# A streaming encoder layer on eight cores: the mixers' swap of activations in a block, with the order of values, squares and sample work changed

## The chip, the cores and the metric

One Trainium2 chip; all 8 cores run the same program, each on one of the eight prompt streams and two of the sixteen sample streams. The metric is the device time of the slowest core in microseconds.

## The reference

One encoder layer over 4096 prompt rows and 32 sample rows per core, width 1024, bf16 matmuls:

```
x = x + 1/2 * post1(SwiGLU_1(pre1(x)))                         # F1, d_ff 2816
h = pre2(x); [q|k|v|u|gv|ga|gb] = h @ w_in                     # M, the mixer
    A  = sink_attention(q, k, v, rel_bias)                     # window of 128 + own chunk of 64
    B  = gelu(u) * (W_s @ layer_norm(gelu(gv)) + b_s)          # chunks of 128 positions
    m  = sigmoid(ga) * (A @ w_branch_attn) + sigmoid(gb) * (B @ w_branch_gmlp)
x = x + post2(m @ w_out)
x = x + 1/2 * post3(SwiGLU_2(pre3(x)))                         # F2
```

pre and post are RMS norms with gains. The outputs are x, the last keys and values, the sample's new keys and values and its layer-normed gv rows.

## The kernel before

The prompt is cut into eight tiles of 512 rows. The program runs F1 over all eight tiles, then the mixer over all, then F2 over all: 24 stages. Tile 0 carries the 32 sample rows too. Two tiles of x fit in the core's memory (`xbuf`, by parity of the tile), so between stages the finished tile is stored to `xsc` and the next one of the same parity is loaded ("the swap"). All weights pass through a ring of six slots of 512 KB. In the mixer, `window()` gives every engine the same order of events: S are the score groups (16, or 24 with the sample), P the products of probabilities and values, Q, GV, GA, GB, U parts of the input projection, LN the layer norm, GT the spatial gate, BA the attention branch, and GTS the sample's gate. The probabilities of a group are exponentials in `Pb`, transposed by a DMA into `PT`, then multiplied with the values. SyncE issues the weight loads, the swap and the transposes from one queue, in order.

Of the kernel before, what the change touches and what calls it, by code (L numbers as in the profile page):

```python
# [8 lines left out]
F32 = mybir.dt.float32  # L9
# [5 lines left out]
D = 1024  # L15
# [16 lines left out]
SEMS += ["tr%d" % s for s in range(5)] + ["pt%d" % s for s in range(4)] + ["at0", "at1", "xl0", "xl1", "xm0", "xm1", "lnS", "xs"]  # L32
# [117 lines left out]
def window(samp):  # L150

    n = 24 if samp else 16
    out = [("Q", 0), ("Q", 1), ("Q", 2), ("Q", 3), ("S", 0), ("Q", 4), ("Q", 5), ("S", 1), ("Q", 6), ("Q", 7), ("S", 2)]
    fill = []
    for half in range(2):
        fill += [("GV", 4 * half + tt) for tt in range(4)] + ([("GVS", half)] if samp else [])
    fill += [("GA", c) for c in range(8)] + [("GB", c) for c in range(8)]
    per = len(fill) / (n - 3)  # L160
    spent = 0
    for i in range(3, n):
        while fill and (spent < per * (i - 2) - 0.3 or i == n - 1):
            spent += 1
            out.append(fill.pop(0))
        out.append(("S", i))
        if samp and i >= 5:
            out.append(("P", i - 5))
        elif i % 2 and i >= 5:
            out += [("P", i - 5), ("P", i - 4)]  # L170
    if samp:
        out += [("U", 0), ("P", n - 5), ("U", 1), ("GE", 0), ("P", n - 4), ("U", 2), ("P", n - 3), ("U", 3), ("LN", 0),
                ("P", n - 2), ("U", 4), ("U", 5), ("P", n - 1), ("LN", 1), ("U", 6), ("U", 7), ("LN", 2)]
    else:
        out += [("U", 0), ("U", 1), ("GE", 0), ("U", 2), ("P", n - 4), ("P", n - 3), ("U", 3), ("U", 4), ("LN", 0), ("U", 5),
                ("P", n - 2), ("P", n - 1), ("LN", 1), ("U", 6), ("U", 7), ("LN", 2)]
    out += [("BA", 0), ("BA", 1), ("BA", 2), ("BA", 3), ("GT", 0), ("GT", 1), ("BA", 4), ("GT", 2), ("GT", 3), ("BA", 5),
            ("GT", 4), ("GT", 5), ("BA", 6), ("GT", 6), ("GT", 7), ("BA", 7)]
    return out + ([("GTS", 0)] if samp else [])
# [8 lines left out]
def build_program(known=None):  # L188
# [42 lines left out]
    with ExitStack() as es:  # L231
# [65 lines left out]
        lngS, lnbS = postD[0:32, 0:1024], postD[0:32, 1024:2048]  # L297
# [3 lines left out]
        Pbx = stmp[:, 2, :].bitcast(BF16).rearrange("p (h n) -> p h n", h=4)  # L301
        PTx = stmp[:, 3, :].bitcast(BF16).rearrange("p (c q) -> p c q", c=8)
# [78 lines left out]

        def carry_of(k):
            return max(i for i in range(k) if SCHED[i].ph == "M")
# [13 lines left out]
        def npt(k):  # L397
            return 3 if SCHED[k].samp else 4

        def pt_buf(k, i):  # L400
            s = i % npt(k)
            return PT[:, s] if s < 3 else PTx

        def p_buf(k, i):
            s = i % npt(k)
            return Pb[:, s] if s < 3 else Pbx
# [71 lines left out]
        def tensor_program(e):  # L478
# [150 lines left out]

            def scores(k, i):  # L630
                gr = group(k, i)
                Q, g, s, lo = gr["Q"], gr["g"], gr["s"], gr["lo"]
                set0 = ((i + 1) % 2) * 2
                if i == 0:
                    w.wait_ge("kcopy", k)
                    w.wait_ge("vcopy", k)
                    if SCHED[k].last:
                        w.wait_ge("krows", k)
                    if not SCHED[k].first:
                        w.wait_ge("carry", carry_of(k))  # L640
                elif i == 1:
                    begin(k, 0)
                    begin(k, 1)
                    if SCHED[k].samp:
                        w.wait_ge("kvS", k)
                else:
                    w.wait_ge("expo", k, i - 2)
                w.wait_ge("qcopy", k, 2 * g + 1)
                if s is not None:
                    w.wait_ge("qcS", k)  # L650
                    w.wait_ge("ld", "end")
                for c in (2 * g, 2 * g + 1):
                    for kh in range(2):
                        r = slice(kh * 64, (kh + 1) * 64)
                        o = bank(k, set0 + kh)[0:Q, (c % 2) * 256:(c % 2 + 1) * 256]
                        if s is None:
                            q0 = gr["qb"] * 128
                            ins = e.matmul(out=o[:, lo:256], lhsT=qT[r, c, q0:q0 + 128], rhs=kT[r, q0 + lo:q0 + 256],  # L658
                                           start=True, stop=True)
                        else:  # L660
                            e.matmul(out=o[:, 0:128], lhsT=qTS[r, c, s * 16:(s + 1) * 16], rhs=kTc[r, s, :], start=True, stop=True)
                            ins = e.matmul(out=o[:, 128:144], lhsT=qTS[r, c, s * 16:(s + 1) * 16],
                                           rhs=kTS[r, s * 16:(s + 1) * 16], start=True, stop=True)
                ins.then_inc(S["score"], up("score", k, i))
# [30 lines left out]
            def mixer(k):  # L695
# [32 lines left out]
                for kind, c in window(st.samp):  # L728
# [14 lines left out]
                    elif kind == "GTS":  # L743
                        w.wait_ge("vnS", k)
                        w.wait_ge("ugelu", k, "S")
                        for cc in range(8):
                            ins = e.matmul(out=bank(k, 5)[:, 256 + cc * 32:288 + cc * 32], lhsT=hbS[:, cc * 128:(cc + 1) * 128],
                                           rhs=wsTs[:, cc // 2, :], start=True, stop=True)
# [16 lines left out]
                    elif kind == "BA":  # L765
# [11 lines left out]
                        fm_group(k, slot, c % 2, AT, ba_banks(k)[c % nb]).then_inc(S["ba"], up("ba", k, c))  # L777
                    elif kind in FILLS:
# [21 lines left out]
                if st.samp:  # L800
                    w.wait_ge("gmS", k)
                    for c in range(8):
                        fm_sample(k, piece(k, BA + c // 2), c % 2, ATS, 5, c * 32).then_inc(S["sx"], up("sx", k, "ba", c))
                for c in range(8):
# [9 lines left out]
                    ins.then_inc(S["bg"], up("bg", k, c))  # L814
                    if st.samp:
                        fm_sample(k, slot, c % 2, gmS, 5, 256 + c * 32).then_inc(S["sx"], up("sx", k, "bg", c))
# [46 lines left out]
        def scalar_program(e):  # L863
# [54 lines left out]
            def ffn(k):  # L918
                st = SCHED[k]
                more = k + 1 < len(SCHED)  # L920
                for j in range(11):
                    if more and j == (9 if swapped(k + 1) else 6):
                        for n in range(SCHED[k + 1].n):
                            prenorm_sq(k + 1, n, junk)
                    if more and j == (10 if swapped(k + 1) else 8):
                        prenorm_scale(k + 1)
                    for fc in (2 * j, 2 * j + 1):
                        w.wait_ge("gate", k, fc)
                        if fc >= 2:
                            w.wait_ge("act", k, fc - 2)  # L930
                        e.activation(out=sgt[:, fc % 2, :], in_=bank(k, (fc % 2) * 2), func=AF.Silu).then_inc(  # L931
                            S["silu"], up("silu", k, fc))
                        if st.samp and fc in (7, 15, 21):
                            bb, n = fc // 8, (BATCHES[fc // 8][1] - BATCHES[fc // 8][0]) * 32
                            w.wait_ge("sx", k, "u", fc)
                            if bb:
                                w.wait_ge("actS", k, bb - 1)
                            e.activation(out=sgS[:, 0:n], in_=bank(k, 4 + bb % 2)[:, 0:n], func=AF.Silu).then_inc(
                                S["siluS"], up("siluS", k, bb))
                post_sq(k)  # L940

            def exps(k, i):
# [4 lines left out]
                if i >= npt(k):  # L947
                    w.wait_ge("pt%d" % (i % npt(k)), k, i - npt(k))
                elif i == 3 and SCHED[k - 1].samp:
                    w.wait_ge("xd", k - 1, "S")  # L950
# [96 lines left out]
        def vector_program(e):  # L1047
# [122 lines left out]
            def ffn(k):  # L1170
                st = SCHED[k]
                more = k + 1 < len(SCHED)
                for j in range(11):
                    if k == 0 and 7 <= j < 10:
                        init(j - 7)
                    if more and j == (9 if swapped(k + 1) else 6):
                        prenorm_rstd(k + 1)
                    for fc in (2 * j, 2 * j + 1):
# [10 lines left out]
                        if st.samp and fc in (7, 15, 21):  # L1189
# [6 lines left out]
                                S["actS"], up("actS", k, bb))  # L1196
                if more:
# [87 lines left out]
            def gv_norm(k):  # L1285
# [11 lines left out]
                w.wait_ge("nw", ("ln", k), 11)  # L1297
                if st.samp:
# [9 lines left out]
                for tt in range(3):  # L1308
                    e.tensor_scalar(out=vn[:, tt, :], in0=gvbuf[:, tt, :], scalar1=mv5[:, tt, 0:1], scalar2=rln[:, tt:tt + 1],
                                    op0=ALU.subtract, op1=ALU.mult).then_inc(S["vn"], up("vn", k, tt))  # L1310

            def mixer(k):
# [19 lines left out]
                for kind, c in window(st.samp):  # L1332
# [21 lines left out]
                    elif kind == "GTS":  # L1354
# [4 lines left out]
                        w.wait_ge("gm", k, 7)  # L1359
                        s8 = stmp[:, 0, 0:256].rearrange("p (c t) -> p c t", c=8)  # L1360
                        e.tensor_tensor(out=s8, in0=bank(k, 5)[:, 256:512].rearrange("p (c t) -> p c t", c=8),
# [55 lines left out]
        def gpsimd_program(e):  # L1417
# [10 lines left out]
            def mixer(k):  # L1428
                st = SCHED[k]
                for kind, c in window(st.samp):  # L1430
# [5 lines left out]
                    if (kind, c) == ("LN", 2):  # L1436
                        w.wait_ge("nw", ("ln", k), 11)
                        if st.samp:
                            w.wait_ge("vnS", k, 2)
# [69 lines left out]
        def sync_program(e):  # L1509
# [132 lines left out]
            def mixer(k):  # L1642
# [7 lines left out]
                if st.samp:  # L1650
                    for u in (0, 1):
                        w.wait_ge("xd", k - 1, u)
                    e.dma_start(out=lngS, in_=lng.to_broadcast([32, D])).then_inc(S["lnS"], up("lnS", 0, by=16))
                    e.dma_start(out=lnbS, in_=lnb.to_broadcast([32, D])).then_inc(S["lnS"], up("lnS", by=16))
                base = {"Q": QQ, "GA": GA, "GB": GB, "U": UU, "BA": BA}
                for kind, c in window(st.samp):
                    if kind == "S" and c < 4:
                        swap_out(k - 1, c)
                    elif kind == "S" and c < 8:
                        swap_in(k - 1, c - 4)  # L1660
# [16 lines left out]
                    elif kind == "P" and c % 4 == 3:  # L1677
                        A_transpose(k, c // 4)
                    p = -1
# [85 lines left out]
```

## Time and profile before

| | before |
|---|---|
| timed runs, us | 3358.53 and 3555.1, median 3456.82 |
| the profiled execution's own time, us | 3204.75 |
| its span (slowest core), us | 3203.2 |
| spans of the eight cores, us | 3183.2 to 3203.2 |
| granted TensorE clock, eight cores | 0.978 to 0.981 |

Lines of the profile's page: busy time and share of the span by engine, then tenths of busy time in 40 equal slices of the span.

```profile
PE 2974.2 (93%) x16050; PEld 1357.9 (42%) x16050; DVE 1384.3 (43%) x2469; ACT 1002.4 (31%) x2014; POOL 388.9 (12%) x421
PE   3788999999999987998999989999999999999997
DVE  1213322322322475777676766777332232332322
ACT  2201221221222361636354453644312212212211
PEclk9889999999999998999999999999999999999999
DMA  9999788788788675979989797988765556675753
```

PE is TensorE, DVE VectorE, ACT ScalarE, SPq SyncE's queue. F1 fills the first third of the span, the mixers the middle (about 1090 to 2240 us, the one with the sample first, until about 1300 us), F2 the rest.

### The profile page before, as it was taken

What the parts mean: (1) busy time and instruction counts of PE and PEld (TensorE: products, weight loads), DVE (VectorE), ACT (ScalarE), POOL (GpSimd) and SP (SyncE); (2) the same over time, 40 slices, a digit from 0 to 9 for tenths busy, and PEclk for the clock granted to TensorE, in tenths of its full rate; (3) what the DMA queues carried; (4) which work ended last, traced back from release to release, by engine and by line L of the source; (5) the groups of instructions that cost most, each with busy time, mean ns of one, the idle gap of its engine ahead of it and who ended that gap; (6) DMA issues with size and microseconds to landing.
All of it is one profiled execution on the core that took longest, in us unless ns stands there. A gap on an engine that the chain in (4) does not pass through costs nothing.

```text
span 3203.2 us, 48195 instructions; the slowest of 8 cores (3183.2 to 3203.2 us)
## 1 busy us (share of the span) xinstructions
PE 2974.2 (93%) x16050; PEld 1357.9 (42%) x16050; DVE 1384.3 (43%) x2469; ACT 1002.4 (31%) x2014; POOL 388.9 (12%) x421
## 2 busy tenths in 40 slices
PE   3788999999999987998999989999999999999997
PEld 1333444444444443444444434444444544444443
DVE  1213322322322475777676766777332232332322
ACT  2201221221222361636354453644312212212211
POOL 1101000000000013131231413134000000000000
PEclk9889999999999998999999999999999999999999
DMA  9999788788788675979989797988765556675753
GB/s 165 201 199 235 179 233 219 176 236 217 184 230 228 180 169 115 251 183 238 204 207 235 188 245 184 244 194 182 188 210 175 185 165 198 204 216 165 213 188 112
DMA packets 523343, 635.74 MB, mean 198 GB/s; under 512 B 312752, under 2 KB 398368, under 8 KB 523104
## 3 DMA queue, kind: packets, MB, share of 16 engines
q1 hardware_dynamic: 414640, 549.17, 62.4%
q0 software_dynamic: 108464, 83.50, 17.3%
q8 instruction: 136, 2.23, 0.3%
q14 instruction: 103, 0.84, 0.1%
HBM read 552.95 MB, written 98.49 MB: 203 GB/s over the span
## 4 chain that ended last, share of the span: by engine, by line
PE 73%; DMA 8%; SPq 5%; DVE 5%; issue 3%; ACT 2%; POOL 2%; DVEq 0%; ACTq 0%; POOLq 0%
PE ps L539 42%; PE ps L598 19%; PE ps L847 4%; PE ps L812 3%; DMA xbuf<-xp 2%; SPq L1630 2%; PE ps L761 1%; DMA PT<-Pb 1%; DMA ring<-f1u 1%; ACT Pb L893 1%; SPq L1621 1%; POOL bufABC L1445 1%; PE ps L687 1%; POOL bufD L1440 1%; PE ps L658 1%
## 5 line engine op out<-in xcount | busy, mean ns | idle before, releaser
L539 PE MATMUL ps<-hT,ring 128*128 128x512 bf16 x7744 | 1736.8, 382 | 111.0 <-DVE hT L1094 45.2
L539 PEld LDWEIGHTS ps<-hT,ring 128*128 128x128 bf16 x7744 | 744.2, 98 | 1005.8 <-issue 159.6
L598 PE MATMUL ps<-ring,bufABC 128*128 128x512 bf16 x2816 | 615.9, 380 | 0.0
L1183 DVE TENSOR_TENSOR bufABC<-ps,sgt 128x512 bf16<-128x512 f32 x352 | 242.0, 691 | 812.9 <-PE ps L539 759.3
L931 ACT ACTIVATE sgt<-ps 128x512 f32<-128x512 f32 x352 | 208.1, 595 | 908.5 <-PE ps L539 908.1
L598 PEld LDWEIGHTS ps<-ring,bufABC 128*128 128x128 bf16 x2816 | 274.0, 98 | 338.5 <-issue 12.7
L914 ACT ACTIVATE Pb<-ps 128x512 bf16<-128x512 f32 (+1 forms) x198 | 118.2, 597 | 828.3 <-PE ps L598 573.6
L1214 DVE TENSOR_TENSOR ps<-ps,biasT 128x1024 f32<-128x1024 f32 (+2 forms) x136 | 161.3, 1186 | 98.2 <-PE ps L658 93.4
L1111 DVE TENSOR_TENSOR bufD<-ps,gb 128x512 f32<-128x512 f32 x64 | 44.3, 692 | 348.2 <-ACT Pb L914 346.8
L955 ACT ACTIVATE Pb<-ps,negm 128x256 bf16<-128x256 f32 (+2 forms) x432 | 164.6, 469 | 12.1 <-DVE negm L1219 10.2
L1216 DVE TENSOR_REDUCE smax<-ps 128x4 f32<-128x1024 f32 (+2 forms) x136 | 160.6, 1181 | 14.0
L1094 DVE TENSOR_TENSOR hT<-hT,gcol 128x1024 bf16<-128x1024 bf16 x96 | 119.3, 1295 | 64.1 <-DMA hT<-gvbuf 64.0
L539 PE MATMUL ps<-bufABC,ring 128*128 128x512 bf16 x512 | 121.0, 388 | 23.0 <-DMA bufABC<-obuf 11.7
L900 ACT ACTIVATE gvbuf<-xbuf,rstd 128x1024 bf16<-128x1024 f32 x96 | 102.3, 1136 | 100.4 <-POOL bufD L1440 78.3
L761 PE MATMUL ps<-ring,hT 128*128 128x512 bf16 x512 | 124.0, 397 | 0.7
L812 PE MATMUL ps<-bufABC,ring 128*128 128x512 bf16 x512 | 114.5, 380 | 2.7 <-POOL bufABC L1445 2.7
L847 PE MATMUL ps<-ring,bufD 128*128 128x512 bf16 x512 | 112.9, 380 | 0.0
L1434 POOL TENSOR_SCALAR hT<-sgt 128x512 bf16<-128x512 f32 x64 | 39.7, 620 | 585.6 <-ACT sgt L1007 585.6
L1461 POOL DMA_DIRECT2D yp<-xbuf x32 | 17.2, 536 | 756.3 <-DVE xbuf L1129 756.0
L1007 ACT ACTIVATE sgt<-ps 128x512 f32<-128x512 f32 x128 | 77.0, 603 | 76.6 <-PE ps L539 75.2
L1488 POOL DMA_DIRECT2D wsc<-win x33 | 27.5, 903 | 502.4 <-PE ps L539 502.4
L539 PEld LDWEIGHTS ps<-bufABC,ring 128*128 128x128 bf16 x512 | 48.7, 99 | 80.5 <-issue 31.8
(176 smaller groups left out, 1936.5 us busy)
## 6 DMA issues: line engine op xcount, KB each, us to landing
ring<-wsc SPq DMA_DIRECT2D x759, 512.0 KB, 5.1
xsc<-xbuf SPq DMA_DIRECT2D x56, 512.0 KB, 10.4
wsc<-ring SPq DMA_DIRECT2D x33, 512.0 KB, 8.4
xbuf<-xsc SPq DMA_DIRECT2D x32, 512.0 KB, 7.7
yp<-xbuf POOLq DMA_DIRECT2D x32, 512.0 KB, 7.2
xbuf<-xp SPq DMA_DIRECT2D x28, 512.0 KB, 11.7
xbuf<-xsc POOLq DMA_DIRECT2D x6, 2048.0 KB, 12.2
wsc<-win POOLq DMA_DIRECT2D x17, 512.0 KB, 15.9
```

Source lines behind the costliest of these rows:

```text
L539: ins = e.matmul(out=bank(k, b), lhsT=ring[:, slot, kc * 256 + lc * 128:kc * 256 + (lc + 1) * 128], rhs=rhs[:, kc, :], start=(kc == 0), st ...
L598: ins = e.matmul(out=bank(k, b)[0:rows(u), :], lhsT=lhsT, rhs=ring[:, sd, at + i * 512:at + (i + 1) * 512], start=(fc == 0), stop=(fc == 21))
L761: ins = e.matmul(out=bank(k, b)[0:P, :], lhsT=lhs[:, kc, :], rhs=ring[:, slot, kcl * 512:(kcl + 1) * 512], start=(kc == 0), stop=(kc == 7))
L812: ins = e.matmul(out=bank(k, 6 + c % 2), lhsT=ring[:, slot, kc * 256 + (c % 2) * 128:kc * 256 + (c % 2 + 1) * 128], rhs=gmT[:, kc, :], sta ...
L847: ins = e.matmul(out=bank(k, b)[0:rows(u), :], lhsT=lhsT, rhs=ring[:, slot, kcl * 512:(kcl + 1) * 512], start=(kc == 0), stop=(kc == 7))
L914: e.activation(out=junk[0:rows(u), 0:512], in_=bank(k, post_bank(half, u))[0:rows(u), :], func=AF.Square, scale=1.0 / 32 if st.ph == "M" e ...
L931: e.activation(out=sgt[:, fc % 2, :], in_=bank(k, (fc % 2) * 2), func=AF.Silu).then_inc(S["silu"], up("silu", k, fc))
L955: ins = e.activation(out=p_buf(k, i)[0:Q, kh * 2 + e2, lo:n], in_=bank(k, set0 + kh)[0:Q, e2 * 256 + lo:e2 * 256 + n], func=AF.Exp, bias=n ...
L1094: e.tensor_tensor(out=h, in0=h, in1=gcol[:, gi, :].unsqueeze(2).to_broadcast([128, 8, P]), op=ALU.mult).then_inc(S["hT"], up("hT", k, u))
L1183: e.tensor_tensor(out=act[:, fc, :], in0=bank(k, (fc % 2) * 2 + 1), in1=sgt[:, fc % 2, :], op=ALU.mult).then_inc(S["act"], up("act", k, fc))
L1214: e.tensor_tensor(out=s4, in0=s4, in1=b4, op=ALU.add).then_inc(S["neg"], up("neg", k, i, 0))
L1216: e.tensor_reduce(out=smax[0:Q, :].rearrange("p (k e) -> p k e", k=2), in_=s4, axis=mybir.AxisListType.X, op=ALU.max, negate=True).then_in ...
```

## The change

SyncE's mixer program issues the four stores of the swap together at the last q projection ahead of the first scores (they stood with score groups 0 to 3), and the four loads with score groups 2 to 5 (they stood with 4 to 7). In mixers without the sample, a fifth buffer for `Pb` and `PT` is taken from `stmp`, and each pair of values is placed one score group later. In F1 stages whose successor works on a swapped tile, the squares of the next pre-norm stand one each behind the last SiLUs instead of in a block, and the scaling behind the last SiLU; in all other FFN stages the squares stand at j = 6 and the scaling at j = 8 (they stood at 9 and 10 where the tile was swapped). In the mixer with the sample, the sample's gate product, its attention branch and its layer norm rows change place, their bank and their scratch buffers.

```diff
@@ window(samp) @@
         if samp and i >= 5:
             out.append(("P", i - 5))
-        elif i % 2 and i >= 5:
-            out += [("P", i - 5), ("P", i - 4)]
+        elif not samp and i % 2 == 0 and i >= 6:
+            out += [("P", i - 6), ("P", i - 5)]
     if samp:
-        out += [("U", 0), ("P", n - 5), ("U", 1), ("GE", 0), ("P", n - 4), ("U", 2), ("P", n - 3), ("U", 3), ("LN", 0),
-                ("P", n - 2), ("U", 4), ("U", 5), ("P", n - 1), ("LN", 1), ("U", 6), ("U", 7), ("LN", 2)]
+        out += [("U", 0), ("P", n - 5), ("U", 1), ("GE", 0), ("P", n - 4), ("U", 2), ("P", n - 3), ("U", 3), ("P", n - 2),
+                ("U", 4), ("LN", 0), ("P", n - 1), ("U", 5), ("LN", 1), ("U", 6), ("U", 7), ("BA", 0), ("BA", 1), ("LN", 2),
+                ("BA", 2), ("BA", 3), ("BAS", 0), ("GT", 0), ("GT", 1), ("BA", 4), ("GT", 2), ("GT", 3), ("BA", 5), ("GTS", 0)]
     else:
-        out += [("U", 0), ("U", 1), ("GE", 0), ("U", 2), ("P", n - 4), ("P", n - 3), ("U", 3), ("U", 4), ("LN", 0), ("U", 5),
-                ("P", n - 2), ("P", n - 1), ("LN", 1), ("U", 6), ("U", 7), ("LN", 2)]
-    out += [("BA", 0), ("BA", 1), ("BA", 2), ("BA", 3), ("GT", 0), ("GT", 1), ("BA", 4), ("GT", 2), ("GT", 3), ("BA", 5),
-            ("GT", 4), ("GT", 5), ("BA", 6), ("GT", 6), ("GT", 7), ("BA", 7)]
-    return out + ([("GTS", 0)] if samp else [])
+        out += [("U", 0), ("P", n - 6), ("P", n - 5), ("U", 1), ("GE", 0), ("U", 2), ("P", n - 4), ("P", n - 3), ("U", 3),
+                ("U", 4), ("P", n - 2), ("P", n - 1), ("LN", 0), ("U", 5), ("LN", 1), ("U", 6), ("U", 7), ("LN", 2), ("BA", 0),
+                ("BA", 1), ("BA", 2), ("BA", 3), ("GT", 0), ("GT", 1), ("BA", 4), ("GT", 2), ("GT", 3), ("BA", 5)]
+    return out + [("GT", 4), ("GT", 5), ("BA", 6), ("GT", 6), ("GT", 7), ("BA", 7)]
@@ buffers @@
-            return 3 if SCHED[k].samp else 4
+            return 3 if SCHED[k].samp else 5
@@ tensor: mixer @@
+                        if st.samp and c >= 4:
+                            ba_sample(k, c)
+                    elif kind == "BAS":
+                        w.wait_ge("ugelu", k, "S")
+                        for cc in range(4):
+                            ba_sample(k, cc)
...
-                if st.samp:
-                    w.wait_ge("gmS", k)
-                    for c in range(8):
-                        fm_sample(k, piece(k, BA + c // 2), c % 2, ATS, 5, c * 32).then_inc(S["sx"], up("sx", k, "ba", c))
                 for c in range(8):
...
+                    if st.samp and c == 0:
+                        w.wait_ge("gmS", k)
@@ scalar: ffn (late(k): the tile of k is swapped and stage k - 1 is an F1) @@
-                    if more and j == (9 if swapped(k + 1) else 6):
+                    if more and not late(k + 1) and j == 6:
                         for n in range(SCHED[k + 1].n):
                             prenorm_sq(k + 1, n, junk)
-                    if more and j == (10 if swapped(k + 1) else 8):
+                    if more and not late(k + 1) and j == 8:
                         prenorm_scale(k + 1)
...
+                        if more and late(k + 1) and fc >= 22 - SCHED[k + 1].n:
+                            prenorm_sq(k + 1, fc - 22 + SCHED[k + 1].n, junk)
...
+                if more and late(k + 1):
+                    prenorm_scale(k + 1)
                 post_sq(k)
@@ sync: mixer @@
-                    if kind == "S" and c < 4:
-                        swap_out(k - 1, c)
-                    elif kind == "S" and c < 8:
-                        swap_in(k - 1, c - 4)
+                    if (kind, c) == ("Q", 3):
+                        for u in range(4):
+                            swap_out(k - 1, u)
+                    elif kind == "S" and 2 <= c < 6:
+                        swap_in(k - 1, c - 2)
```

## Rows read from the trace of the kernel before

**Rows 1.** TensorE's waits, whole span: line, releaser: total us, times, longest us.

```profile
PE ps L687 <- DMA PT<-Pb: 23.7, 8, 8.0
PE ps L539 <- ACT sgt L931: 15.7, 6, 3.6
PE ps L539 <- DMA bufABC<-obuf: 11.7, 7, 2.8
PE ps L539 <- DVE hT L1374: 11.3, 1, 11.3
PE ps L687 <- DVE obuf L1244: 10.7, 11, 1.8
PE ps L687 <- DMA stmp<-stmp: 6.1, 5, 2.2
```

**Rows 2.** DMA issues on the page: count, KB each, us from issue to landing.

```profile
ring<-wsc SPq DMA_DIRECT2D x759, 512.0 KB, 5.1
xsc<-xbuf SPq DMA_DIRECT2D x56, 512.0 KB, 10.4
```

More of the change, by code:

```diff
@@ L31 @@
 SEMS += ["ring%d" % s for s in range(NSLOT)] + ["conv%d" % s for s in range(NCONV)]
-SEMS += ["tr%d" % s for s in range(5)] + ["pt%d" % s for s in range(4)] + ["at0", "at1", "xl0", "xl1", "xm0", "xm1", "lnS", "xs"]
+SEMS += ["tr%d" % s for s in range(5)] + ["pt%d" % s for s in range(5)] + ["at0", "at1", "xl0", "xl1", "xm0", "xm1", "lnS", "xs"]
 SEMS += ["xi%d" % s for s in range(4)] + ["xw%d" % s for s in range(4)] + ["wb%d" % s for s in range(NSLOT)] + ["rc%d" % s for s in range(NSLOT)]
@@ L296, in build_program @@
         obuf = sb("obuf", [128, 2, 16, 64], BF16)
-        lngS, lnbS = postD[0:32, 0:1024], postD[0:32, 1024:2048]
+        lngS = Pb[0:32, 1:3, :, :].rearrange("p a b c -> p (a b c)").bitcast(F32)
+        lnbS = PT[0:32, 0:2, :, :].rearrange("p a b c -> p (a b c)").bitcast(F32)
         stmp = sb("stmp", [128, 4, 512], F32)
@@ L300, in build_program @@
         gvS_o = postS = stmp[0:32, 2:4, :].rearrange("p a b -> p (a b)")
-        Pbx = stmp[:, 2, :].bitcast(BF16).rearrange("p (h n) -> p h n", h=4)
-        PTx = stmp[:, 3, :].bitcast(BF16).rearrange("p (c q) -> p c q", c=8)
+        Pbx = [stmp[:, b, :].bitcast(BF16).rearrange("p (h n) -> p h n", h=4) for b in (2, 0)]
+        PTx = [stmp[:, b, :].bitcast(BF16).rearrange("p (c q) -> p c q", c=8) for b in (3, 1)]
         sgt = sb("sgt", [128, 2, 512], F32)
@@ L380, in swapped, with late @@
             return p is not None and SCHED[p].t != SCHED[k].t
+        def late(k):
+            return swapped(k) and SCHED[k - 1].ph == "F1"
         def carry_of(k):
@@ L397, in npt @@
         def npt(k):
-            return 3 if SCHED[k].samp else 4
+            return 3 if SCHED[k].samp else 5
         def pt_buf(k, i):
             s = i % npt(k)
-            return PT[:, s] if s < 3 else PTx
+            return PT[:, s] if s < 3 else PTx[s - 3]
         def p_buf(k, i):
             s = i % npt(k)
-            return Pb[:, s] if s < 3 else Pbx
+            return Pb[:, s] if s < 3 else Pbx[s - 3]
         def u_bank(c):
@@ L628, in down_bank, with ba_sample @@
                         w.wait_ge("ym", k, 0, "S")
+            def ba_sample(k, c):
+                fm_sample(k, piece(k, BA + c // 2), c % 2, ATS, 5, c * 32).then_inc(S["sx"], up("sx", k, "ba", c))
             def scores(k, i):
@@ L744, in mixer @@
                         w.wait_ge("vnS", k)
-                        w.wait_ge("ugelu", k, "S")
+                        w.wait_ge("norm", k, n - 1)
                         for cc in range(8):
-                            ins = e.matmul(out=bank(k, 5)[:, 256 + cc * 32:288 + cc * 32], lhsT=hbS[:, cc * 128:(cc + 1) * 128],
+                            ins = e.matmul(out=bank(k, 4)[:, cc * 32:32 + cc * 32], lhsT=hbS[:, cc * 128:(cc + 1) * 128],
                                            rhs=wsTs[:, cc // 2, :], start=True, stop=True)
@@ L948, in exps @@
                     w.wait_ge("pt%d" % (i % npt(k)), k, i - npt(k))
-                elif i == 3 and SCHED[k - 1].samp:
+                elif i >= 3 and SCHED[k - 1].samp:
                     w.wait_ge("xd", k - 1, "S")
@@ L1175, in ffn @@
                         init(j - 7)
-                    if more and j == (9 if swapped(k + 1) else 6):
+                    if more and not late(k + 1) and j == 6:
                         prenorm_rstd(k + 1)
@@ L1196, in ffn @@
                                 S["actS"], up("actS", k, bb))
+                if more and late(k + 1):
+                    prenorm_rstd(k + 1)
                 if more:
@@ L1297, in gv_norm @@
                 w.wait_ge("nw", ("ln", k), 11)
+                for tt in range(3):
+                    e.tensor_scalar(out=vn[:, tt, :], in0=gvbuf[:, tt, :], scalar1=mv5[:, tt, 0:1], scalar2=rln[:, tt:tt + 1],
+                                    op0=ALU.subtract, op1=ALU.mult).then_inc(S["vn"], up("vn", k, tt))
                 if st.samp:
@@ L1307, in gv_norm @@
                     w.wait_ge("vnS", k, 2)
-                for tt in range(3):
-                    e.tensor_scalar(out=vn[:, tt, :], in0=gvbuf[:, tt, :], scalar1=mv5[:, tt, 0:1], scalar2=rln[:, tt:tt + 1],
-                                    op0=ALU.subtract, op1=ALU.mult).then_inc(S["vn"], up("vn", k, tt))
             def mixer(k):
@@ L1358, in mixer @@
                         w.wait_ge("gatS", k)
-                        w.wait_ge("gm", k, 7)
-                        s8 = stmp[:, 0, 0:256].rearrange("p (c t) -> p c t", c=8)
-                        e.tensor_tensor(out=s8, in0=bank(k, 5)[:, 256:512].rearrange("p (c t) -> p c t", c=8),
+                        w.wait_ge("gmS", k, 0)
+                        s8 = sgS[:, 0:256].rearrange("p (c t) -> p c t", c=8)
+                        e.tensor_tensor(out=s8, in0=bank(k, 4)[:, 0:256].rearrange("p (c t) -> p c t", c=8),
                                         in1=lgcol[:, :].unsqueeze(2).to_broadcast([128, 8, 32]), op=ALU.mult).then_inc(
@@ L1437, in mixer @@
                         w.wait_ge("nw", ("ln", k), 11)
-                        if st.samp:
-                            w.wait_ge("vnS", k, 2)
                         e.tensor_scalar(out=vn[:, 3, :], in0=gvbuf[:, 3, :], scalar1=mv5[:, 3, 0:1], scalar2=rln[:, 3:4],
@@ L1649, in mixer @@
                     i += 1
[L1650 to L1654, printed above, removed]
                 base = {"Q": QQ, "GA": GA, "GB": GB, "U": UU, "BA": BA}
                 for kind, c in window(st.samp):
-                    if kind == "S" and c < 4:
-                        swap_out(k - 1, c)
-                    elif kind == "S" and c < 8:
-                        swap_in(k - 1, c - 4)
+                    if (kind, c) == ("Q", 3):
[3 more added lines that the diff above has]
+                        swap_in(k - 1, c - 2)
                     if (kind, c) == ("S", 1):
@@ L1678, in mixer @@
                         A_transpose(k, c // 4)
+                        if st.samp and c == n - 1:
+                            for i2 in range(n - 3, n):
+                                w.wait_ge("pv", k, i2)
+                            e.dma_start(out=lngS, in_=lng.to_broadcast([32, D])).then_inc(S["lnS"], up("lnS", 0, by=16))
+                            e.dma_start(out=lnbS, in_=lnb.to_broadcast([32, D])).then_inc(S["lnS"], up("lnS", by=16))
                     p = -1
```

## The prediction

> TensorE bounds the kernel: it is busy for 93% of the 3203.2 us span, so the change can only win back its idle time.
>
> In the eight mixers the edit bears on TensorE's waits for transposed probabilities: 23.7 us for PT and 6.1 us for its extra buffer [rows 1]. The values move one score group later, a fifth buffer allows it, and the swap traffic is issued before most transposes instead of between them. I take 22 us of the 29.8 us away. The last transpose of the attention result (11.7 us) keeps about its place, because the values now end a little earlier at best: 2 us.
>
> In the seven F1 stages that are followed by a swapped tile, a block of four squares delays SiLU and TensorE waits 15.7 us [rows 1]. Placed singly after the last SiLUs they cost perhaps 4 us: 12 us gained. The scaling comes some 7 us later, still well inside the down projection of about 39 us.
>
> In the mixer with the sample rows, the branch product waits 11.3 us behind the layer norm's chain, and the serial values wait 10.7 us [rows 1]. Moving the sample's part behind the prompt rows should give 8 us.
>
> Against that, four stores in a block are 2 MB, each 10.4 us to landing, ahead of weight loads of 5.1 us [rows 2]; six ring slots cover about 20 us of work, so I charge 1 us a mixer, 8 us in all.
>
> Sum: 22 + 2 + 12 + 8 - 8 = 36 us, 1.1% of the span.
>
> The strongest way to the other side: the block of stores holds back the weights and first transposes by 10 us in each mixer, and F2's earlier squares wait for their tile; the gain is gone and 50 us come on top, 3510 us on the scale of the timed runs.
>
> The two timed runs lie 6% apart (3358.53 and 3555.1 us) and the profiled execution took 3204.75 us, so the range is wide through the measurement and not through the change. Predicted: 3456.82 less 1.1%, 3418 us, range 3160 to 3490 us; faster by over 2% 0.17, within 2% 0.74, slower by over 2% 0.09.

## The result, and the profile after

| | before | after |
|---|---|---|
| median of all timed runs, us | 3383.66 (10 runs) | 3186.5 (11 runs) |
| lowest and highest, us | 3205.62, 3637.66 | 3175.89, 3460.23 |
| the profiled execution's own time, us | 3204.75 | 3186.75 |
| ratio of the times, 95% interval | | 0.9921 [0.9905, 0.9937] |

The two medians can't be compared: most runs of before, and three of after, fell into executions in which whole dies run at a lower clock, and the ratio leaves these out. The change is a gain of 0.8%, some 25 us.

Lines of the profile's page of after (about 2% of the matmul records of this core are missing):

```profile
PE 2958.4 (93%) x15739; PEld 1361.4 (43%) x16050; DVE 1384.0 (43%) x2469; ACT 1001.5 (31%) x2014; POOL 388.7 (12%) x421
PE   3789999999999889999998989999999999999997
DVE  1213323323332566766766666776332322332322
ACT  2211222222122452544536263544222212212211
PEclk9899999999999999999999999999999999999999
```

TensorE's waits over the whole span of after, the same view as [rows 1], on the slowest core:

```profile
PE ps L749 <- DVE bufD L1318: 22.5, 23, 2.1
PE ps L696 <- DMA PT<-Pb: 21.4, 6, 8.1
...
PE ps L749 <- POOL bufD L1457: 9.0, 8, 1.3
PE ps L696 <- DMA stmp<-stmp: 6.6, 4, 3.2
...
PE ps L544 <- DVE hT L1393: 3.7, 1, 3.7
```

The wait for SiLU (15.7 us in [rows 1]) is gone, and that for the sample's part (11.3 us) is down to 3.7 us. The wait for transposed probabilities is nearly what it was: 21.4 + 6.6 against 23.7 + 6.1 us. On top stands one that has grown: the spatial gate (L749) waits 22.5 us for VectorE's layer norm output and 9.0 us for GpSimd's quarter of it. The same two waits before:

```profile
PE ps L740 <- POOL bufD L1440: 5.6, 6, 1.1
...
PE ps L740 <- DVE bufD L1309: 0.2, 1, 0.2
```

Where the time moved is seen by stretch. Busy time of each engine in a stretch, then granted clock, DMA share and GB/s: before, then after; the first row of each is the seven F1 stages with tiles 1 to 7, the second the seven mixers without the sample.

```profile
241.50:1090.50 849.00, 818.52 (x3714) 366.13 (x3713) 246.37 (x447) 191.91 (x355) 37.00 (x45) 0.98 0.84 211
1284.90:2251.40 966.50, 907.86 (x5442) 416.90 (x5441) 692.08 (x1171) 474.38 (x1002) 263.57 (x261) 0.98 0.92 213
```

```profile
236.50:1052.30 815.80, 804.18 (x3640) 365.15 (x3713) 247.66 (x446) 191.82 (x354) 36.90 (x45) 0.99 0.87 219
1242.10:2229.50 987.40, 915.26 (x5337) 421.35 (x5441) 688.68 (x1170) 473.96 (x1002) 263.37 (x261) 0.97 0.91 209
```

F1 is 33 us shorter, the mixers are 21 us longer on these cores. The mean over the eight cores, worked out from the traces, stage ends taken at the last square of the post-norm; the last column sums TensorE's waits of over 0.15 us:

| stretch | before, us | after, us | TensorE's waits before, after, us |
|---|---|---|---|
| F1, tile 0 | 235.6 | 232.1 | 84.5, 81.7 |
| F1, tiles 1 to 7 | 849.6 | 816.6 | 32.4, 8.3 |
| mixer with the sample | 195.1 | 190.0 | 30.5, 25.6 |
| seven other mixers | 960.2 | 973.4 | 50.7, 56.0 |
| F2 and the end | 951.8 | 952.7 | 1.5, 2.2 |

The 3.5 us of tile 0 in F1 are not read as gained: its time lay between 229.6 and 235.6 us in the profiles of all kernels here. F1 with tiles 1 to 7 gained more than its waits fell (33.0 against 24.1 us), and the seven mixers lost more than theirs rose (13.2 against 5.3 us). The rest is TensorE's lower clock: the mean granted clock went from 0.984 to 0.995 in F1 and from 0.986 to 0.977 in the mixers.

### The profile page after: what moved, and what is told of

It is laid out like the page before. It is cut to its first block, busy times and chain, and to the rows that moved or that the text cites. A ratio compares the mean times of both kernels' runs of the same rounds, so it can differ in the third digit from the quotient of the medians.

```text
span 3185.2 us, 47872 instructions; the slowest of 8 cores (3131.4 to 3185.2 us)
## 1 busy us (share of the span) xinstructions
PE 2958.4 (93%) x15739; PEld 1361.4 (43%) x16050; DVE 1384.0 (43%) x2469; ACT 1001.5 (31%) x2014; POOL 388.7 (12%) x421
## 4 chain that ended last, share of the span: by engine, by line
PE 74%; SPq 7%; DMA 7%; DVE 5%; issue 3%; POOL 2%; ACT 1%; DVEq 0%; ACTq 0%; POOLq 0%
PE ps L544 44%; PE ps L603 19%; PE ps L860 4%; PE ps L823 3%; SPq L1647 2%; SPq L1638 1%; DMA PT<-Pb 1%; PE ps L770 1%; DVE bnst L1298 1%; POOL bufD L1457 1%; DMA stmp<-stmp 1%; DMA ring<-f1u 1%; POOL bufABC L1462 1%; PE ps L696 1%; DMA ring<-wsc 1%
## 5 line engine op out<-in xcount | busy, mean ns | idle before, releaser
L544 PE MATMUL ps<-hT,ring 128*128 128x512 bf16 x7536 | 1718.0, 382 | 94.5 <-DVE hT L1111 44.3
L972 ACT ACTIVATE Pb<-ps,negm 128x256 bf16<-128x256 f32 (+2 forms) x376 | 142.0, 464 | 4.0 <-DVE negm L1238 3.9
L913 ACT ACTIVATE gvbuf<-xbuf,rstd 128x1024 bf16<-128x1024 f32 x96 | 102.2, 1136 | 114.0 <-POOL bufD L1457 90.4
L544 PE MATMUL ps<-bufABC,ring 128*128 128x512 bf16 x496 | 128.8, 410 | 7.0 <-DVE hT L1393 3.7
L770 PE MATMUL ps<-ring,hT 128*128 128x512 bf16 x502 | 115.0, 379 | 2.5 <-issue 1.0
L823 PE MATMUL ps<-bufABC,ring 128*128 128x512 bf16 x502 | 113.5, 379 | 2.2 <-POOL bufABC L1462 1.3
L1024 ACT ACTIVATE sgt<-ps 128x512 f32<-128x512 f32 x128 | 77.1, 602 | 108.5 <-PE ps L544 106.8
L1478 POOL DMA_DIRECT2D yp<-xbuf x32 | 17.1, 535 | 761.9 <-DVE xbuf L1146 761.9
```

Of the source, the lines that this page charges most:

```text
L544: ins = e.matmul(out=bank(k, b), lhsT=ring[:, slot, kc * 256 + lc * 128:kc * 256 + (lc + 1) * 128], rhs=rhs[:, kc, :], start=(kc == 0), st ...
L770: ins = e.matmul(out=bank(k, b)[0:P, :], lhsT=lhs[:, kc, :], rhs=ring[:, slot, kcl * 512:(kcl + 1) * 512], start=(kc == 0), stop=(kc == 7))
L823: ins = e.matmul(out=bank(k, 6 + c % 2), lhsT=ring[:, slot, kc * 256 + (c % 2) * 128:kc * 256 + (c % 2 + 1) * 128], rhs=gmT[:, kc, :], sta ...
L972: ins = e.activation(out=p_buf(k, i)[0:Q, kh * 2 + e2, lo:n], in_=bank(k, set0 + kh)[0:Q, e2 * 256 + lo:e2 * 256 + n], func=AF.Exp, bias=n ...
```

## What held back F1, read from the traces

ScalarE in an F1 stage of before, in order of time (start, duration, what; in brackets the idle time before it and what ended it):

```profile
561.17 1.06 ACT L893 ACTIVATE Pb<-xbuf 128x1024 bf16<-128x1024 f32 x1 [6.01 <-DMA xbuf<-xp]
...
565.95 1.07 ACT L931 ACTIVATE sgt<-ps 128x512 f32<-128x512 f32 x2
```

TensorE in the same microseconds:

```profile
559.65 3.40 PE L539 MATMUL ps<-hT,ring 128*128 128x512 bf16 x15
566.67 2.52 PE L539 MATMUL ps<-hT,ring 128*128 128x512 bf16 x8 [3.62 <-ACT sgt L931]
570.41 5.89 PE L539 MATMUL ps<-hT,ring 128*128 128x512 bf16 x17 [1.22 <-DVE bufABC L1183]
```

and the stretches around it, columns as above:

```profile
552.00:560.00 8.00, 8.00 (x39) 3.63 (x37) 1.38 (x2) 0.60 (x1) 0.43 (x1) 1.00 1.05 254
...
568.00:575.00 7.00, 5.78 (x15) 1.81 (x14) 2.69 (x9) 4.75 (x5) 0.00 (x0) 0.53 0.09 21
575.00:583.00 8.00, 8.00 (x39) 3.63 (x37) 1.19 (x3) 0.60 (x1) 0.00 (x0) 1.00 0.84 135
```

ScalarE stood 6.01 us at the first square, because the swapped tile had not landed, then ran four squares in 4.8 us, and two SiLUs were behind them; neither overtook the squares. VectorE stood too, at the reciprocal root that follows the squares, and the products of SiLU were behind that:

```profile
566.42 0.17 DVE L1082 TENSOR_SCALAR nwv<-var 128x4 f32<-128x4 f32 x1 [9.48 <-ACT Pb L893]
...
569.57 1.29 DVE L1183 TENSOR_TENSOR bufABC<-ps,sgt 128x512 bf16<-128x512 f32 x2
```

Both SiLUs were done by 567.0 us, but their products started at 569.57 us, right behind the root. TensorE ran dry for 3.62 us (SiLU) and 1.22 us (product), and right behind that the granted clock is 0.53: nearly all of those 7 us at 1.2 GHz, before it is back at 2.4 GHz. So this stage lost more than its idle time. The Trainium skill, "TensorE: Matmul & The Clock Gate", section "HAM oscillation — how this bites in real kernels", describes waits for data inside a matmul loop that leave the next matmuls at the lower clock; this trace agrees, with 0.53 behind the gap. Not every pair of gaps did so: in the stage of tile 6 on this core, with gaps of 0.75 and 1.85 us, the granted clock stayed 1.00.

How much of the wait at the block's head did TensorE feel? In the stages of tiles 2 to 6 its wait for SiLU was the head's wait less 2.4 us, in 36 of the 40 stages of the eight cores: 6.01 and 3.62 us, 5.43 and 3.04, 3.13 and 0.75 on this core, 7.26 and 4.87 on core 5. In the stage of tile 1 the head waited 1.1 to 2.2 us and TensorE didn't wait for SiLU on any core. So the block of four squares had room by itself, with 2.4 us to spare. In the last stage, with a fifth square for the sample rows, 1.4 us were to spare.

The same stage work after the change: the wait for the load (2.27 us) falls into the slack between two SiLUs.

```profile
545.17 0.60 ACT L944 ACTIVATE sgt<-ps 128x512 f32<-128x512 f32 x1 [2.86 <-PE ps L544]
548.04 1.06 ACT L906 ACTIVATE Pb<-xbuf 128x1024 bf16<-128x1024 f32 x1 [2.27 <-DMA xbuf<-xp]
```

## The experiments

**The squares one by one, alone.** The kernel before, with only this:

```diff
-                    if more and j == (9 if swapped(k + 1) else 6):
+                    if more and not late(k + 1) and j == (9 if swapped(k + 1) else 6):
...
+                        if more and late(k + 1) and fc >= 22 - SCHED[k + 1].n:
+                            prenorm_sq(k + 1, fc - 22 + SCHED[k + 1].n, junk)
```

and scaling and reciprocal root moved behind the last SiLU for these stages.

> The kernel before with one part of the change alone: in the seven F1 stages with a swapped successor the squares stand one behind each of the last four SiLUs and the scaling behind the last one. Theory (the whole gain of the change is made in these stages, idle time plus the lower clock that follows it): F1 stages 1 to 7 fall from 850 to about 817 us, ratio to before 0.990, which is faster than the whole change. Rival (only the 17 us of waits for SiLU are gained, the rest comes from the mixers): ratio 0.995.

Measured: ratio 0.9883 [0.9795, 0.997]. The interval alone doesn't part 0.990 from 0.995; the stretch does. F1 of tiles 1 to 7:

```profile
232.20:1046.80 814.60, 806.29 (x3714) 364.94 (x3713) 247.25 (x447) 191.69 (x354) 36.90 (x45) 1.00 0.86 220
```

814.6 us, where before had 849.0. (Four of the eight cores ran these stages at the full clock, in 811.5 to 819.6 us. The row is of one of them, and nothing else of this profile is read.) The whole of the F1 gain comes from this part.

**The squares as a block, but later.** The same kernel with the four squares together behind SiLU 20:

```diff
-                        if more and late(k + 1) and fc >= 22 - SCHED[k + 1].n:
-                            prenorm_sq(k + 1, fc - 22 + SCHED[k + 1].n, junk)
+                        if more and late(k + 1) and fc == 20:
+                            for n in range(SCHED[k + 1].n):
+                                prenorm_sq(k + 1, n, junk)
```

> The kernel before with the squares in F1 kept as one block of four, but placed behind SiLU 20 instead of ahead of SiLU 18, the scaling behind the last SiLU. Theory (ScalarE stood still at the head of the block for the tile's load, 5 to 6 us, and that plus the block of 4.8 us held back SiLU; the block alone fits): at least 28 of the 33 us stay gained, ratio 0.990 to 0.991. Rival (the block's own 4.8 us are what TensorE waits for): most of the gain is lost, ratio 0.996 to 1.0, with waits for SiLU still over 10 us in F1.

Measured: ratio 0.9911 [0.9861, 0.9961]. ScalarE in F1, and the stretch of the seven stages:

```profile
552.66 0.60 ACT L935 ACTIVATE sgt<-ps 128x512 f32<-128x512 f32 x1 [2.58 <-PE ps L543]
553.15 1.05 ACT L897 ACTIVATE Pb<-xbuf 128x1024 bf16<-128x1024 f32 x1
...
557.92 0.58 ACT L935 ACTIVATE sgt<-ps 128x512 f32<-128x512 f32 x1
```

```profile
236.40:1053.40 817.00, 809.03 (x3714) 365.52 (x3713) 247.43 (x447) 193.16 (x355) 36.87 (x45) 0.99 0.85 219
```

The block still takes 4.8 us, but doesn't wait at its head, and no wait for SiLU is left in F1 on any core. This run alone doesn't clear the block at its old place: behind SiLU 20 only one more SiLU follows, and the reciprocal root has moved as well. F2 of the kernel before does. There the block stood ahead of SiLU 18, as in F1, with its tile already there:

```profile
2547.41 1.05 ACT L893 ACTIVATE Pb<-xbuf 128x1024 bf16<-128x1024 f32 x1
...
2552.18 0.58 ACT L931 ACTIVATE sgt<-ps 128x512 f32<-128x512 f32 x1
```

F2 shows no wait of TensorE for SiLU on any core, and its stages without sample rows take 114.0 us. So the block's length wasn't the cost; its wait for the tile, with SiLUs and the root behind it, was. How the gain divides between the moved squares and the moved root was not measured: TensorE's waits of before were 17.2 us for SiLU and 5.7 us for the products behind the root (mean of eight cores).

**The statistics ahead of the last values.** The whole change, with one slot of the seven mixers moved back:

```diff
-                ("U", 4), ("P", n - 2), ("P", n - 1), ("LN", 0), ("U", 5), ("LN", 1),
+                ("U", 4), ("LN", 0), ("P", n - 2), ("P", n - 1), ("U", 5), ("LN", 1),
```

> The whole change, but in the seven mixers without the sample the first slot of layer norm statistics stands ahead of the last pair of values, as it did before. Theory (the mixers lost 13 us because the statistics moved behind the last normalisation and the spatial gate waits for the chain that they start, 25 us of waits at the gate): the chain starts about 3 us earlier, the mixers win back 10 to 15 us, ratio to before 0.988. Rival (the loss comes from the swap traffic in a block, or from the lag of the values): mixers stay at 973 us, ratio 0.992.

Measured: ratio 0.9828 [0.9759, 0.9896]. The seven mixers, and the waits in them:

```profile
1245.90:2195.50 949.60, 902.34 (x5442) 414.06 (x5441) 690.57 (x1171) 474.10 (x1002) 263.31 (x261) 0.99 0.94 217
```

```profile
PE ps L696 <- DMA PT<-Pb: 18.8, 6, 7.7
PE ps L749 <- POOL bufD L1457: 7.1, 7, 1.1
...
PE ps L749 <- DVE bufD L1318: 0.7, 3, 0.3
```

The gate's wait for VectorE is 0.7 us, where the same stretch of after had 18.6:

```profile
PE ps L749 <- DVE bufD L1318: 18.6, 20, 1.5
```

The rivals, block and lag of the values, are both still in this kernel, and the loss is gone. The mixers took 943.1 us against 973.4 (mean of eight cores): 30 us came back where 10 to 15 were expected. TensorE's waits account for 15 of them (56.0 to 41.1 us); the rest came with the clock, 0.977 to 0.994.

**The swap spread out again.** The whole change, with stores at score groups 0 to 3 and loads at 4 to 7, as before.

> The whole change, but the mixers' swap is issued as before: stores with score groups 0 to 3, loads with groups 4 to 7. Theory (layer norm slot): the block is worth little either way, ratio to before 0.992 within 0.002. Rival (the block of stores slows the mixers by contention): the 13 us come back, ratio 0.988. If the block helped the scores, the ratio is 0.994 or more and the first score groups end later than 71.4 us into the stage.

Measured: ratio 0.9877 [0.9811, 0.9942]; the seven mixers of the slowest core:

```profile
1241.10:2208.50 967.40, 911.09 (x5337) 420.52 (x5441) 688.52 (x1171) 474.82 (x1002) 263.83 (x261) 0.97 0.90 212
```

The ratio lies at the rival's value, and its interval holds both, so this run alone decides nothing. The late slot's wait at the gate is still there: 17.1 us for VectorE. As the rival had it, 12 of the 13 us came back in the mixers (961.5 us, mean of eight cores, against 973.4); the waits for transposed probabilities were 12.0 us where they were 19.3.

**The whole change again, unedited**, since the mixers of before's code had taken 960 us in one profile and 948 us in another (that with the late block of squares).

> The whole change once more, unedited, to stand beside the other runs: the mixers of the kernel before took 960 us in its own profile and 948 us in the run with the late block of squares, so parts can only be compared within like conditions. Theory (the statistics' slot behind the last values costs the mixers about 25 us, swap block nearly neutral): mixers 960 to 975 us, ratio to before 0.990 to 0.993. Rival (the slot costs little, and the 943 us with the slot ahead came from quieter memory traffic): mixers 945 to 955 us, ratio 0.985 or less.

Measured: ratio 0.9888 [0.9856, 0.992], where the first time it was 0.9921 [0.9905, 0.9937]; so ratios from different rounds are not to be read to a third of a per cent. The mixers took 970.2 us (mean of eight cores), within what the theory gave, and the new wait of the gate is there again:

```profile
PE ps L749 <- DVE bufD L1318: 17.1, 19, 1.5
```

**Both edits: statistics ahead of the last values, and the swap spread.**

> The whole change with both edits: statistics ahead of the last pair of values, and the swap issued as before (stores with score groups 0 to 3, loads with 4 to 7). With the run that has the swap in a block and this slot, with the whole change and with the run that has the swap spread and the late slot, this makes four corners. Theory (slot alone counts): mixers 935 to 945 us, the same as with the block, ratio 0.982 to 0.984. Rival (the swap in a block costs the mixers some 8 to 12 us through later transposes, as 962 against 973 us of two runs with the late slot would have it): mixers near 932 us, ratio 0.980 or less, and the last score group ends about 2 us earlier in a stage than with the block.

Measured: ratio 0.9813 [0.9765, 0.9861]; in the same rounds the unedited change had 0.9888. All four runs took 3144 to 3170 us, the three fastest of the four unedited ones 3176 to 3182 us.

```profile
1248.10:2192.20 944.10, 895.14 (x5337) 414.50 (x5441) 690.10 (x1171) 474.52 (x1002) 263.67 (x261) 0.99 0.94 218
```

The four corners, seven mixers, mean of eight cores in us:

| | swap in a block | swap spread |
|---|---|---|
| statistics behind the last values | 973.4 and 970.2 | 961.5 |
| statistics ahead of them | 943.1 | 941.6 |

The slot is worth 20 to 30 us: 27 and 30 with the block, 20 with the swap spread. The block costs 9 to 12 us with the late slot and 1.5 us with the early one, each from single profiles, and equal mixer code has differed by 13 us between profiles; the block's own effect is therefore not settled. The waits for transposed probabilities don't settle it either: with the late slot 19.3 and 16.6 us with the block and 12.0 us spread, with the early slot 17.4 and 17.5 us. The last score group ended 71.2 to 71.4 us into a mixer with the block, and 69.4 and 70.3 us with the swap spread.

How the slot works, in means over eight cores and seven mixers, us from the stage's start:

| | before | after | statistics ahead, swap in a block |
|---|---|---|---|
| last score group's scores end | 73.0 | 71.4 | 71.3 |
| first statistics start | 81.6 | 83.7 | 79.6 |
| last values normalised | 86.4 | 83.8 | 84.2 |
| last statistics end | 89.3 | 90.1 | 87.1 |
| VectorE starts the layer norm's output | 94.0 | 94.8 | 91.8 |
| first and last part of the gate | 97.7, 106.5 | 95.8, 108.5 | 94.8, 104.1 |

After the change TensorE reaches the gate 1.9 us earlier than before, but the layer norm's output starts 0.8 us later. So TensorE stands inside the gate, and its last part ends 2.0 us later than before: 14 us over seven mixers. With the statistics ahead of the last values the output starts 3.0 us earlier than after, and the gate's last part ends 4.4 us earlier.

VectorE in one mixer of after, then TensorE at the gate there:

```profile
1333.85 3.06 DVE L1318 TENSOR_SCALAR bufD<-gvbuf,mv,rstd 128x1024 bf16<-128x1024 f32 x3
1334.82 0.22 PE L749 MATMUL ps<-wsT,bufD 128*128 128x128 bf16 x1 [1.37 <-DVE bufD L1318]
1336.34 0.22 PE L749 MATMUL ps<-wsT,bufD 128*128 128x128 bf16 x1 [1.30 <-DVE bufD L1318]
1337.06 0.22 PE L749 MATMUL ps<-wsT,bufD 128*128 128x128 bf16 x1 [0.51 <-DVE bufD L1318]
1338.38 0.69 PE L749 MATMUL ps<-wsT,bufD 128*128 128x128 bf16 x5 [1.10 <-POOL bufD L1457]
1338.87 3.62 PE L544 MATMUL ps<-bufABC,ring 128*128 128x512 bf16 x8
...
1348.12 1.89 PE L544 MATMUL ps<-bufABC,ring 128*128 128x512 bf16 x8
```

TensorE takes one matmul for each quarter that VectorE hands over. The eight matmuls of 128x512 behind it take 3.62 us; the same eight behind a later gate part take 1.89 us. That is the lower clock again, at half speed.

## Why the prediction was right in direction and wrong in size

The forecast was 3418 us, 1.1% under the median of two timed runs; the measured median was 3186.5 us and the ratio 0.9921 [0.9905, 0.9937], a gain of 0.8%. The change is faster because F1 gained 33 us and the mixer with the sample 5 us, while the seven other mixers gave back 13 us. F1 gained because the next tile's squares no longer stand waiting for their load ahead of SiLUs that TensorE needs: with this part alone the seven F1 stages took 811.5 to 819.6 us on the four cores that ran them at the full clock, where the cores of before took 843.7 to 858.5. The mixers lost because the layer norm's first statistics came to stand behind the last pair of values on VectorE: with that one slot moved back the seven mixers took 943.1 us against 973.4.

That the sum of 36 us came near the 25 us measured is luck: two of its terms were wrong and their errors offset each other. F1, put at 12 us, gave 33. The seven mixers, put at 24 us of gain less 7 us for the stores, lost 13. And both rested on the premise that the change can only win back TensorE's idle time. Of the 33 us about 9 were not idle time, and of the 13 us about 8, but matmuls at the lower clock. Point by point:

- **The level, wrong.** The step took 1.1% off 3456.82 us, the median of the two timed runs at hand. Both (3358.53 and 3555.1 us) lay 5 to 11% above the profiled execution at 3204.75 us, and the four fastest runs of before took 3205.6 to 3209.5 us. 1.1% off 3204.75 would have been 3170 us, 0.5% under the measured median.
- **F1, right place, too small.** The forecast took 12 us out of 15.7 us of waits for SiLU, blaming a block of four squares. The seven stages fell from 849.6 to 816.6 us. Two things were left out. VectorE's products waited as well, behind the reciprocal root that waits for the squares (4.8 us of TensorE's waits on the slowest core, 5.7 as the mean of the cores); and behind gaps the clock stood at 1.2 GHz (0.53 granted in the 7 us behind gaps of 3.62 and 1.22 us). That second part is about 9 of the 33 us: the waits fell from 32.4 to 8.3 us, and 33.0 less 24.1 is 8.9. The block's length was also not the reason. ScalarE had stood up to 7.9 us at its head for the swapped tile's load, and TensorE's wait for SiLU was that time less 2.4 us in 36 of 40 stages. In the second pass of feed-forward stages (F2), with the same block at the same place but its tile there, TensorE never waited for SiLU. Kept as a block of 4.8 us but placed behind SiLU 20, with the reciprocal root behind the last SiLU, it left 817.0 us and no wait for SiLU, ratio 0.9911 [0.9861, 0.9961].
- **The seven mixers, wrong.** The forecast gained 24 us (22 for transposed probabilities, 2 for the attention result) less 7 us for the stores. They lost 13 us. The step that failed was to take away 22 of 29.8 us of waits for transposed probabilities, because a fifth buffer allows later values and the swap is issued earlier: this wait went from 24.0 to 19.3 us as the mean of the cores. The wait for the attention result, put at 2 us of gain, went from 12.3 to 2.8 us. What was overlooked is the layer norm: the new order puts its first statistics behind the last pair of values in VectorE's queue. They start 2.1 us later and the output 0.8 us later, while TensorE comes to the spatial gate 1.9 us earlier. TensorE's waits there for VectorE and GpSimd rise from 5.1 to 24.7 us, and the mean granted clock in these mixers fell from 0.986 to 0.977. With that one slot moved back the mixers took 943.1 us against 973.4 and the ratio was 0.9828 [0.9759, 0.9896]. With the swap spread as well it was 0.9813 [0.9765, 0.9861], in the same rounds in which the unedited change had 0.9888 [0.9856, 0.992].
- **The forecast's mechanism in the mixers, not seen.** With the statistics early and the swap spread, the mixers take 941.6 us, where before's code took 960.2 in one profile and 947.5 in another. Yet the wait for transposed probabilities is 17.5 us there, between the 24.0 and 14.6 us of before's code in those two profiles; so no saving by later values or a fifth buffer is shown. What fell in every kernel with the new order is the wait for the attention result, from 12.3 and 12.2 us to between 1.7 and 3.4 us; up to 4.0 us of new waits for ScalarE's GELU at the same product take a part of that back. In the new order the last pair of values also stands one part of the input projection earlier, ahead of it instead of behind it, and is normalised 2.2 to 4.2 us earlier. That this is why the wait fell is argued; no run moved that pair alone.
- **The sample's mixer, about right.** 8 us were forecast, 5 came: the branch product's wait fell from 11.3 to 3.4 us, the serial values kept theirs (11.4 and 11.5 us, mean of cores), and the gate took 6.1 us of new waits.
- **The stores in a block, open.** The forecast charged 8 us. Spreading them again gave 9 to 12 us with the late statistics and 1.5 us with the early ones, within the 13 us by which equal code has differed between profiles. That they start a mixer's weights late, the strongest way to the other side, did not come: weights cost the seven mixers 1.0 us. F2's earlier squares, the other half of that way, cost little: 952.7 us against 951.8 as the mean, and 955.7 on the slowest core, where TensorE's waits for VectorE's products rose from 0.8 to 4.1 us.
- **The later scaling in F1, right.** It fits inside the down projection: with squares, reciprocal root and scaling moved alone, F1 stages in which TensorE waited for no weights took 114.0 us each on a core at the full clock, the time of F2's stages.

The Trainium skill, "Perfetto Trace Analysis", section "Optimization Strategy", suggests that the same gap repeating on the main engine can mean too few buffers. Here the repeated gap at the transposed probabilities stayed when the buffers went from four to five, 29.8 to 28.0 us on the slowest core; more buffers did not remove it.

## What to carry to other kernels

An instruction that may wait for a transfer costs its engine's queue, not itself: place it where the next instruction behind it is not due, and judge it by the wait at its head as well as by its length; here a block of 4.8 us cost nothing until its head waited more than 2.4 us. When work is moved, look at which chain starts behind it and at who now arrives early: here statistics that started 2.1 us later and a TensorE that came to the gate 1.9 us earlier added 20 us of waits over seven mixers, more than the 14 us saved at the transposed probabilities and the attention result. Add the lower clock behind each gap to the price of the gap, and take the level of a forecast from the profiled execution when the timed runs lie far from it.

## What the runs showed of the hardware

- Gaps on TensorE were often followed by stretches at 1.2 GHz: 0.53 granted over 7 us behind gaps of 3.62 and 1.22 us, and eight matmuls in 3.62 us where others took 1.89 us, behind four gaps of 0.5 to 1.4 us. Gaps of 0.75 and 1.85 us in another F1 stage of the kernel before left the granted clock at 1.00.
- The same mixer code took 960.2 and 947.5 us (mean of eight cores) in the profiles of two kernels that differ only in F1, with the wait for transposes at 24.0 and 14.6 us. A difference of one per cent in such a stretch needs a partner run beside it.
